# A hybrid decoder layer on one Trainium2 core: the transposed factor of a doubling inverse made by VectorE's 32x32 block transposes

## The chip, the cores and the metric

The kernel runs on one core of one Trainium2 chip. Its time is the device time of one execution in microseconds (us). The engines are named as the profile names them: PE is TensorE's matmuls and PEld its weight loads, DVE is VectorE, ACT is ScalarE, POOL is GpSimd, SP is SyncE, which here issues DMAs. Each engine executes its own instructions in program order and waits on semaphores. Everything is in 32-bit floats.

## The reference, cut to what matters

One layer for 1040 prompt tokens (16 of them learned) and 8 samples of 8 tokens: an input projection, a causal convolution, two recurrent mixers side by side (4 heads of a gated delta rule, GDN, and 8 heads of a state-space rule, SSD), an output projection with a layer norm, then a mixture of experts with a second layer norm. The part at hand is the delta rule's triangular system:

```python
m = eye + bc[..., :, None] * kk * dec * (1.0 - eye)      # unit lower triangular, per head and chunk
u_t = lax.linalg.triangular_solve(m, bc[..., None] * vc, left_side=True, lower=True)
w   = lax.linalg.triangular_solve(m, (bc * jnp.exp(gam))[..., None] * kc, left_side=True, lower=True)
```

## The kernel before

There are five stages with barriers between them. The change lies in the second, the chunk loop, which goes through nine tiles of tokens: tile 0 holds the samples and the 16 learned tokens, tiles 1 to 8 hold 128 prompt tokens each. The loop at lines 1082, 1331, 1679 and 1860 (PE, ACT, DVE, POOL) takes tiles 1 to 8 one by one; while tile `i` is prepared, the end of tile `p = i-1` (its state update, its output projection) and of tile `r = i-2` (its layer norm, its router) are done in the same turn. The order on every engine is written out by hand.

The inverse of the triangular factor is built by doubling. `at` (128 rows, 4 heads x 128 columns) is the strictly triangular matrix; a mask per level cuts out of it the blocks that join neighbouring inverted blocks of 1, 2, 4, ... rows. `X` holds the inverse so far, `XT` its transpose, `bt[level % 2]` the masked matrix of the level. It begins with `X = I - (masked at)^T` (`begin_x`) and `XT = I - masked at` (`begin_xt`), and then goes through levels 1 to 6 for tiles 1 to 8 (1 to 3 for tile 0). At level L the PE makes Y = bt^T X (`level_y`, line 881), ACT copies Y out of PSUM (`level_y`, line 1250), the PE makes Z = XT^T Y (`level_z`, line 901, in the last level with operands swapped, line 903), and DVE subtracts Z from X (`level_x`, line 1546). Heads 0, 1 and heads 2, 3 are the halves "a" and "b", each 128x256 and with semaphores of its own. After level L, X is block-diagonal with blocks of 2^(L+1) rows.

Before the change `XT` for level L (2 to 6) comes from four PE transposes of X (line 886, in `level_y` of level L) and two ACT copies (line 1256). The transposed first corner, which `begin_x` needs, comes from `prep_d`: four PE transposes of `bt[0]` into the bank YB (line 839).

Around it stand, in DVE's order of a turn: `lower` (at, and the masked corner, line 1439), `scores_a`, `u_scale` of tile p (line 1512, waits for the PE's `u_product`, lines 856 and 857), `begin_x` (1446), `values` (1474), `cb_mask`, `q_recip`, `begin_xt` (1453), `scores_b` (1468), `s_update` (1517), `cb_decay` (1501), `x1_gain` (1407), `o_scale_a` and `o_scale_b` (1524 to 1533, with a power by POOL, line 1827, between them), `level_x` of level 1, `y_sum`, `x1_add` (1413), `level_x` of level 2, `y_direct`, `y_gate`, `h_update` (1575), and so on. `cb_decay` is waited for by the PE's `ssd_inner` (921), `x1_add` by `x1_transpose` (954), `h_update` by `mix_transpose` (968), and the copy of the router's logits (1596) by the first part of `out_project` (985). POOL makes the level masks (1773), scaled keys (1759, 1760), scaled inputs (1783, 1784), `direct` (1789) and the powers.

Of the kernel before, what the change touches and what calls it, by code (L numbers as in the profile page):

```python
# [90 lines left out]
def upto(t, each):  # L91
    return sum(each(s) for s in range(t))
# [35 lines left out]
def program(nc, a):  # L128
    ctx = ExitStack()
    with ctx:  # L130
# [131 lines left out]
        with nc.Block() as block:  # L262
# [330 lines left out]
        YA, YB, ZA, ZB, G0, G1, D0, D1 = [bank[i][:, :] for i in range(8)]  # L593

        sem("q2", "eg", "relu", "dm", "qd", "kT_ps", "kk_ps", "qk_ps", "vT_ps", "cb_ps", "xT_ps", "bT_ps", "a0_ps",
            "ssk", "k_tok", "x_tok", "b_tok", "kse", "krc", "F", "kno", "kgn", "kd", "at", "a0", "x0", "xt0", "qkr", "qkm", "vt",
            "qse", "cbm", "cbd", "xdt", "xdte", "xd",
            "lv_bt", "lv_ya", "lv_yb", "lv_ysa", "lv_ysb", "lv_za", "lv_zb", "lv_xa", "lv_xb", "lv_ta", "lv_tb", "lv_xta", "lv_xtb",
            "wt_ps", "wt", "u_ps", "u", "o_ps", "s_ps", "st", "oss", "qrc", "rq", "ots1", "ots2", "ote", "opw", "ogr", "og", "on",
            "yst_ps", "yin_ps", "h_ps", "ht", "sz_ps", "y1", "y2", "y4", "y5", "yss", "yse", "ypw", "yn",  # L600
            "mx_ps", "mixo", "mixy", "out0_ps", "out1_ps", "res0", "res1", "bn", "mv", "mve", "lnp", "xg", "x1",
            "xa_ps", "xa", "xb_ps", "xb", "lg_ps", "rlog",
            "m_zero", "m_seq", "m_c", "m_w", "m_q", "z_st", "p_out", "s_out", "z_mm", "z_sg", "z_ev", "l_zb0", "l_za0", "l_zc1", "l_wo",
            "w_ps", "r_ps", "ss_m", "ss_ps", "ss_dec", "ss_new", "sm_ps")
        sem("z_s0", "z_s1", "z_w0", "z_w1")
        sem("l_cv0", "l_cv1", "l_gr", "l_xr0", "l_xr1", "x1_st0", "x1_st1")
        sem(*[f"ch_in{c}" for c in range(4)], *[f"ch_st{c}" for c in range(4)])
# [4 lines left out]
        def lx(t, level):  # L612
            return upto(t, lambda s: levels_of(s) + 1) + 1 + level

        def lt(t, level):
            return upto(t, lambda s: levels_of(s) - 1) + level

        def mk(t):
            return mask[:] if t else smask[:]
# [26 lines left out]
        with nc.Block() as block:  # L646
# [123 lines left out]
            def _(e):  # L770
# [61 lines left out]
                        last = e.transpose(G0[0:n, g * P:(g + 1) * P], c[:, 16 + g, 0:n], ident[:])  # L832
                    last.then_inc(S["bT_ps"], 1)

                def prep_d(i):
                    n = n_of(i)
                    e.wait_ge(S["a0"], i + 1)
                    for h in range(GH):
                        last = e.transpose(YB[0:n, h * P:h * P + n], bt[0][0:n, h, 0:n], ident[0:n, 0:n])
                    last.then_inc(S["a0_ps"], 1)  # L840

                def wt_product(p):
# [32 lines left out]
                def level_y(i, level):  # L875
                    n, cnt = n_of(i), lv(i, level)
                    e.wait_ge(S["lv_bt"], cnt)
                    for bY, bZ, h0, s in HALF:
                        e.wait_ge(S[f"lv_x{s}"], lx(i, level - 1))
                        for q in range(2):  # L880
                            last = e.matmul(bY[0:n, q * P:q * P + n], bt[level % 2][0:n, h0 + q, 0:n], X[0:n, h0 + q, 0:n], start=True, stop=True)  # L881
                        last.then_inc(S[f"lv_y{s}"], 1)
                    if level >= 2:
                        for bY, bZ, h0, s in HALF:
                            for q in range(2):
                                last = e.transpose(bZ[0:n, q * P:q * P + n], X[0:n, h0 + q, 0:n], ident[0:n, 0:n])
                            last.then_inc(S[f"lv_t{s}"], 1)

                def level_z(i, level):
                    n, cnt = n_of(i), lv(i, level)  # L890
                    if level == 1:
                        e.wait_ge(S["xt0"], i + 1)
                        e.wait_ge(S["qkr"], i + 1)
                        e.wait_ge(S["vt"], i + 1)
                    for bY, bZ, h0, s in HALF:
                        e.wait_ge(S[f"lv_ys{s}"], cnt)
                        if level >= 2:
                            e.wait_ge(S[f"lv_xt{s}"], lt(i, level - 1))
                        for q in range(2):
                            if level < levels_of(i):  # L900
                                last = e.matmul(bZ[0:n, q * P:q * P + n], XT[0:n, h0 + q, 0:n], ys[0:n, h0 + q, 0:n], start=True, stop=True)  # L901
                            else:
                                last = e.matmul(bZ[0:n, q * P:q * P + n], ys[0:n, h0 + q, 0:n], XT[0:n, h0 + q, 0:n], start=True, stop=True)
                        last.then_inc(S[f"lv_z{s}"], 1)
# [157 lines left out]
                gate_part(4)  # L1062
                prep_c(0)
                gate_part(4)
                prep_d(0)
                gate_part(4)
                for level in range(1, levels_of(0) + 1):
                    if level == 1:
# [13 lines left out]
                for i in range(1, NTT + 2):  # L1082
# [10 lines left out]
                        u_product(p)  # L1093
                    if prep:
                        prep_c(i)
                        prep_d(i)
                    if post and not first:
                        if prep:
                            e.wait_ge(S["x_tok"], i + 1)
# [53 lines left out]
            def _(e):  # L1153
# [177 lines left out]
                for i in range(1, NTT + 2):  # L1331
                    p, r = i - 1, i - 2
                    prep, post, tail = i < NTT, p < NTT, 0 <= r
                    first = p == 0
                    if prep:
                        keys(i)
                    if post and not first:
                        wt_copy(p)
                    if prep:
                        tokens(i)  # L1340
                    if post and not first:
                        o_squares(p)
                    if not prep:
                        if post:
                            o_normal(p)
                            mix_y(p)
                        x1_copy(r, 0)
                        x1_copy(r, 1)
                        continue
                    for level in range(1, levels_of(i) + 1):  # L1350
                        level_y(i, level)
                        if level >= 2:
                            level_t(i, level - 1)
                        if level == 1 and not first:
                            o_normal(p)
                        if level == 2:
                            if tail:
                                x1_copy(r, 0)
                        if level == 3:
                            y_squares(i)  # L1360
                            if tail:
                                x1_copy(r, 1)
                        if level == 4:
                            mix_y(p)
                            y_normal(i)
                        if i + 1 < NTT:
                            if level == 4:
                                gap(i + 1, 0, 4)
                            if level == 5:
                                gap(i + 1, 4, NH)  # L1370
                            if level == 6:
                                decay(i + 1)
                                square(i + 1)

            @block.vector
            def _(e):
# [64 lines left out]
                def begin_x(i):  # L1441
                    n = n_of(i)
                    idn = bc1(ident[0:n, 0:n], n, 2, n)
                    e.wait_ge(S["a0_ps"], i + 1)
                    for bY, bZ, h0, s in HALF:
                        e.tensor_tensor(X[0:n, h0:h0 + 2, 0:n], idn, heads(YB)[0:n, h0:h0 + 2, 0:n], ALU.subtract).then_inc(S[f"lv_x{s}"], 1)

                def begin_xt(i):
                    n = n_of(i)
# [90 lines left out]
                def level_x(i, level):  # L1540
                    n, cnt = n_of(i), lv(i, level)
                    for bY, bZ, h0, s in HALF:
                        e.wait_ge(S[f"lv_z{s}"], cnt)
                        Xd = X if level < levels_of(i) else XT
                        d = Xd[0:n, h0:h0 + 2, 0:n]
                        e.tensor_tensor(d, d, heads(bZ)[0:n, 0:2, 0:n], ALU.subtract).then_inc(S[f"lv_x{s}"], 1)  # L1546

                def y_sum(i):
                    m = m_of(i)
# [129 lines left out]
                for i in range(1, NTT + 2):  # L1679
# [46 lines left out]
                        o_scale_b(p)  # L1726
                    for level in range(1, levels_of(i) + 1):
                        level_x(i, level)
                        if level == 1:
                            y_sum(i)  # L1730
                            if tail:
                                x1_add(r)
                        if level == 2:
                            y_direct(i)
                            y_gate(i)
                            h_update(i)
                        if level == 3:
                            mix_o(p)
                            y_eps(i)
                        if level == 4 and tail:  # L1740
                            logits(r)
                        if level == 6:
                            res_half(p, 0)

            @block.gpsimd
            def _(e):
# [15 lines left out]
                def level_mask(i, level):  # L1762
# [3 lines left out]
                        if i:  # L1766
                            e.wait_ge(S["lv_yb"], lv(i - 1, levels_of(i - 1)))
                    elif level == 2:
                        e.wait_ge(S["a0_ps"], i + 1)
                        e.wait_ge(S["xt0"], i + 1)  # L1770
                    else:
                        e.wait_ge(S["lv_yb"], lv(i, level - 2))
# [775 lines left out]
```

## Time and profile before

| | |
|---|---|
| three runs | 1642.82, 1646.29, 1647.12 us (median 1646.29) |
| profiled execution | span 1641.5 us from first to last instruction; that is the time its rows add up to |
| PE busy | 1487.8 us, 91% of the span |
| DVE / ACT / POOL busy | 538.9 / 435.9 / 290.5 us |
| chunk loop, tiles 1 to 8 | from 500.4 to 906.7 us |

Busy time is summed over an engine's instructions. A matmul of 32-bit floats stands as two PE instructions and two weight loads in a trace (four calls give "x8"), a PE transpose as one. An idle time is given in brackets with the engine, tile and line whose work ended last before it was over. The profiled execution's own time outside its span is not listed; its span lies 1.3 us below the fastest of the three runs and 4.8 us below their median.

### The profile page before, as it was taken

Reading aid. Unit: us, or ns where it says so; the run is one execution under the profiler, and the core shown is the slowest. Engines: PE = TensorE matmul, PEld = TensorE weight load, DVE = VectorE, ACT = ScalarE, POOL = GpSimd, SP = SyncE. Lnnn points to the kernel's source line nnn. Section 1 sums busy time; section 2 is a strip of 40 time slices with the busy share of each in tenths; the row PEclk is TensorE's granted clock in tenths of the full one; section 3 lists DMA queues with packets and bytes.
Section 4 is the critical chain, followed back from the end, with each engine's and each line's share of the span. In section 5 each row is a group of like instructions: output and inputs, shape, how many; then the busy total and the mean of one; then the engine's idle time right before and its main releaser. Section 6 shows DMA issues by size and latency. Waiting matters only on the chain. (4 is left out here: it accounts for less than half of the span.)

```text
span 1641.5 us, 34661 instructions
## 1 busy us (share of the span) xinstructions
PE 1487.8 (91%) x14240; PEld 979.1 (60%) x14240; DVE 538.9 (33%) x1270; ACT 435.9 (27%) x1227; POOL 290.5 (18%) x250
## 2 busy tenths in 40 slices
PE   8999999989998999999999857999999999999950
PEld 4666666657566677777777433566666655555530
DVE  2445544413325544455444360111111111111106
ACT  2211111131123344434443100222222222222224
POOL 0000000002124333343333001111111111111115
PEclk9999999989998999999999977999999999999985
DMA  7332233242316122221221187999999999999975
GB/s 257 87 94 70 67 81 81 55 147 82 108 63 247 33 78 103 88 99 46 78 84 40 64 350 275 350 384 375 380 377 371 384 368 384 385 378 382 381 265 217
DMA packets 120115, 334.71 MB, mean 204 GB/s; under 512 B 42808, under 2 KB 72424, under 8 KB 92648
## 3 DMA queue, kind: packets, MB, share of 16 engines
q1 hardware_dynamic: 111160, 306.88, 50.4%
q0 software_dynamic: 7728, 22.29, 5.8%
q10 hardware_dynamic: 1152, 4.52, 0.7%
q8 instruction: 49, 0.80, 0.2%
q14 instruction: 26, 0.21, 0.0%
HBM read 290.37 MB, written 48.14 MB: 206 GB/s over the span
## 5 line engine op out<-in xcount | busy, mean ns | idle before, releaser
L2191 PE MATMUL bank<-sb_arena 128*32 128x256 f32 x6336 | 357.3, 386 | 12.9 <-DMA sb_arena<-w 11.8
L398 PE MATMUL bank<-sb_arena 128*128 128x368 f32 x1056 | 330.6, 476 | 6.7 <-DMA sb_arena<-xT 6.7
L2191 PEld LDWEIGHTS bank<-sb_arena 128*32 128x32 f32 x6336 | 205.1, 112 | 153.9 <-DMA sb_arena<-w 13.8
L398 PEld LDWEIGHTS bank<-sb_arena 128*128 128x128 f32 x1056 | 201.7, 191 | 133.5 <-DMA sb_arena<-w_conv 6.7
L2214 PE MATMUL bank<-sb_arena 128*32 128x256 f32 x3168 | 177.1, 379 | 2.0 <-DMA sb_arena<-w 1.0
L2214 PEld LDWEIGHTS bank<-sb_arena 128*32 128x32 f32 x3168 | 102.7, 110 | 70.7 <-issue 2.5
L985 PE MATMUL bank<-sb_arena 128*128 128x512 f32 (+1 forms) x288 | 131.2, 595 | 6.3 <-DVE sb_rlog L1596 5.0
L2157 POOL DMA_INDIRECT d_acc<-sb_arena,sb_oidx x32 | 46.2, 1444 | 472.1 <-ACT sb_arena L2280 472.1
L2330 DVE SCALAR_TENSOR_TENSOR sb_arena<-sb_arena,bank 128x128 f32<-128x128 f32 x99 | 28.6, 288 | 297.3 <-ACT sb_arena L2266 297.3
L2266 ACT ACTIVATE sb_arena<-bank 128x128 f32<-128x128 f32 x99 | 27.5, 278 | 353.6 <-PE bank L2191 353.6
L782 PE MATMUL bank<-sb_arena 128*128 128x384 f32 (+1 forms) x288 | 96.5, 488 | 7.7 <-PEq L151 7.7
L1546 DVE TENSOR_TENSOR sb_arena<-sb_arena,bank 128x256 f32<-128x256 f32 (+1 forms) x102 | 41.2, 412 | 152.7 <-PE bank L901 99.0
L985 PEld LDWEIGHTS bank<-sb_arena 128*128 128x128 f32 (+1 forms) x288 | 49.8, 184 | 58.8 <-issue 57.1
L782 PEld LDWEIGHTS bank<-sb_arena 128*128 128x128 f32 x288 | 54.5, 195 | 42.8 <-issue 13.5
L470 DVE SCALAR_TENSOR_TENSOR sb_arena<-sb_arena 128x1040 f32<-128x1040 f32 x60 | 78.1, 1302 | 2.1
L1773 POOL TENSOR_TENSOR sb_arena<-sb_arena,sb_mask 128x512 f32<-128x512 f32 x48 | 73.4, 1537 | 14.4 <-DVE sb_arena L1453 5.5
L1813 POOL TENSOR_TENSOR sb_arena<-sb_arena 128x64 f32<-128x64 f32 x4 | 1.2, 320 | 394.1 <-ACT sb_arena L1180 364.8
L881 PE MATMUL bank<-sb_arena 128*128 128x128 f32 (+1 forms) x408 | 57.5, 287 | 14.8 <-DVE sb_arena L1546 14.1
L881 PEld LDWEIGHTS bank<-sb_arena 128*128 128x128 f32 (+1 forms) x408 | 53.9, 200 | 25.5 <-issue 23.6
L1250 ACT ACTIVATE sb_arena<-bank 128x256 f32<-128x256 f32 (+1 forms) x102 | 38.7, 380 | 114.3 <-PE bank L881 111.5
L2321 DVE TENSOR_SCALAR sb_idx<-sb_slot 96x1 int32 x35 | 5.2, 149 | 169.5 <-PE bank L2181 169.0
L466 DVE TENSOR_SCALAR sb_arena<-sb_arena 128x1040 f32<-128x1040 f32 x20 | 16.5, 823 | 129.8 <-ACT sb_arena L333 129.8
(346 smaller groups left out, 1750.0 us busy)
## 6 DMA issues: line engine op xcount, KB each, us to landing
sb_arena<-w SPq DMA_DIRECT2D x204, 1024.0 KB, 30.5
sb_arena<-w_conv SPq DMA_DIRECT2D x28, 512.0 KB, 4.7
sb_arena<-d_conv SPq DMA_DIRECT2D x7, 1792.0 KB, 7.3
d_conv<-sb_arena SPq DMA_DIRECT2D x22, 512.0 KB, 3.3
sb_arena<-d_gam SPq DMA_DIRECT2D x8, 768.0 KB, 4.1
d_x<-sb_arena SPq DMA_DIRECT2D x9, 512.0 KB, 2.6
sb_arena<-xT ACTq DMA_DIRECT2D x8, 552.0 KB, 9.6
sb_arena<-w_out SPq DMA_DIRECT2D x8, 512.0 KB, 7.0
```

The costliest lines, as they stand in the source:

```text
L398: last = e.matmul(bank[3 * r + s][:, 0:TN], wring[n % NV][:, k, :], xT[:, k, TN * s:TN * s + TN], start=(k == 0), stop=(k == KT - 1))
L470: e.scalar_tensor_tensor(aP, raw[r][:, i:i + TP], convw[:, n, i:i + 1], aP, ALU.mult, ALU.add)
L782: mm = e.matmul((D0, D1)[j % 2][:, 0:c1 - c0], gw[m % NSLOT][:, k, :], xT[:, k, c0:c1], start=(k == 0), stop=(k == KT - 1))
L881: last = e.matmul(bY[0:n, q * P:q * P + n], bt[level % 2][0:n, h0 + q, 0:n], X[0:n, h0 + q, 0:n], start=True, stop=True)
L985: last = e.matmul((D0, D1)[half][0:m, :], mixT[:, k, 0:m], wo[:, k, half * 512:(half + 1) * 512], start=(k == 0), stop=(k == KT - 1))
L1250: e.activation(ys[0:n, h0:h0 + 2, 0:n], heads(bY)[0:n, 0:2, 0:n], ACT.Copy).then_inc(S[f"lv_ys{s}"], 1)
L1546: e.tensor_tensor(d, d, heads(bZ)[0:n, 0:2, 0:n], ALU.subtract).then_inc(S[f"lv_x{s}"], 1)
L1773: e.tensor_tensor(bt[level % 2][0:n, :, 0:n], at[0:n, :, 0:n], bc1(mk(i)[0:n, LV + level, 0:n], n, GH, n), ALU.mult).then_inc(S["lv_bt"], 1)
L2157: e.indirect_dma_start(a["d_acc"], bass.IndirectOffsetOnAxis(ap=oidx[:, 0:1], axis=0), eo[0:BLK], None, compute_op=ALU.add).then_inc(S["e_ ...
L2191: mm = e.matmul(bank[r][j * CG:(j + 1) * CG, 0:2 * P], xgT[:, k, g * CG:(g + 1) * CG], w13[s][quarter_of(j, r)][:, k, :], start=(k == 0), ...
L2214: mm = e.matmul(bank[6 + r % 2][j * CG:(j + 1) * CG, 0:256], h, w2[s][c // 2][:, k, (c % 2) * 256:(c % 2 + 1) * 256], start=(k == 0), stop ...
L2330: e.scalar_tensor_tensor(hm[:, r, :], th[:, r, :], 1.0, bank[r][:, 0:P], ALU.add, ALU.mult).then_inc(S["e_s"], 1)
```

## The change

For tiles 1 to 8 the transposes of levels two to five leave the PE: X consists there of blocks of at most 32 rows, and VectorE's transpose, which turns every 32x32 block of its operand in place, gives the transpose of the whole. `level_flip` writes `XT` from X right behind `level_x` of levels 1 to 4, one 128x256 instruction for each half; the ACT copies and the four PE transposes of these levels are gone. The factor for level 6 (blocks of 64 rows) is still made by PE and ACT. The first corner is turned by one 128x512 VectorE transpose from `bt[0]` into X in `begin_x`, `prep_d` is left only for tile 0 (`sample_corner`), and the two subtractions of `begin_x` now read X in SBUF and no longer the bank YB. Some unused semaphore names are gone.

```diff
+        def by_pe(t, level):
+            return t == 0 or level == levels_of(t)
...
+        def lf(t, level):
+            return (t - 1) * (levels_of(1) - 2) + level
...
-                def prep_d(i):
-                    n = n_of(i)
-                    e.wait_ge(S["a0"], i + 1)
+                def sample_corner():
+                    e.wait_ge(S["a0"], 1)
...
-                    if level >= 2:
+                    if level >= 2 and by_pe(i, level):
                         for bY, bZ, h0, s in HALF:
                             for q in range(2):
                                 last = e.transpose(bZ[0:n, q * P:q * P + n], X[0:n, h0 + q, 0:n], ident[0:n, 0:n])
...
-                        if level >= 2:
+                        if level >= 2 and by_pe(i, level):
                             e.wait_ge(S[f"lv_xt{s}"], lt(i, level - 1))
+                        elif level >= 2:
+                            e.wait_ge(S[f"lv_f{s}"], lf(i, level - 1))
...
                     if prep:
                         prep_c(i)
-                        prep_d(i)
...
-                        if level >= 2:
+                        if level >= 2 and by_pe(i, level):
                             level_t(i, level - 1)
...
-                    e.wait_ge(S["a0_ps"], i + 1)
+                    if i == 0:
+                        e.wait_ge(S["a0_ps"], 1)
+                    else:
+                        e.wait_ge(S["a0"], i + 1)
+                        e.transpose(X.rearrange("p h n -> p (h n)"), bt[0].rearrange("p h n -> p (h n)")).then_inc(S["flip0"], 1)
+                        e.wait_ge(S["flip0"], i)
                     for bY, bZ, h0, s in HALF:
-                        e.tensor_tensor(X[0:n, h0:h0 + 2, 0:n], idn, heads(YB)[0:n, h0:h0 + 2, 0:n], ALU.subtract).then_inc(S[f"lv_x{s}"], 1)
+                        corner = heads(YB)[0:n, h0:h0 + 2, 0:n] if i == 0 else X[0:n, h0:h0 + 2, 0:n]
+                        e.tensor_tensor(X[0:n, h0:h0 + 2, 0:n], idn, corner, ALU.subtract).then_inc(S[f"lv_x{s}"], 1)
...
+                def level_flip(i, level):
+                    for bY, bZ, h0, s in HALF:
+                        e.wait_ge(S[f"lv_x{s}"], lx(i, level))
+                        e.transpose(XT[:, h0:h0 + 2, :].rearrange("p h n -> p (h n)"),
+                                    X[:, h0:h0 + 2, :].rearrange("p h n -> p (h n)")).then_inc(S[f"lv_f{s}"], 1)
...
                         level_x(i, level)
+                        if not by_pe(i, level) and not by_pe(i, level + 1):
+                            level_flip(i, level)
                         if level == 1:
                             y_sum(i)
...
-                        e.wait_ge(S["a0_ps"], i + 1)
+                        if i == 0:
+                            e.wait_ge(S["a0_ps"], 1)
+                        else:
+                            e.wait_ge(S["flip0"], i)
                         e.wait_ge(S["xt0"], i + 1)
```

What stands in DVE's queue of one full turn (a tile from 2 to 8) from `u_scale` to `values`, before the change:

```order
L1512 TENSOR_TENSOR sb_arena<-bank,sb_arena 128x512
L1446 TENSOR_TENSOR sb_arena<-sb_ident,bank 128x256 x2
L1474 TENSOR_TENSOR sb_arena<-bank,sb_arena 128x512
L1492 TENSOR_TENSOR sb_arena<-bank,sb_mask 128x256
L1493 TENSOR_SCALAR sb_arena<-bank 128x4
```

and the same place of the changed kernel:

```order
L1524 TENSOR_TENSOR sb_arena<-bank,sb_arena 128x512
L1454 STREAM_TRANSPOSE sb_arena<-sb_arena 128x512
L1458 TENSOR_TENSOR sb_arena<-sb_ident,sb_arena 128x256 x2
L1486 TENSOR_TENSOR sb_arena<-bank,sb_arena 128x512
L1504 TENSOR_TENSOR sb_arena<-bank,sb_mask 128x256
```

One instruction is added ahead of the two subtractions, and their second operand moves from `bank` (PSUM) to `sb_arena` (SBUF).

DVE's queue from `level_x` of level 1 to `level_x` of level 3, before (1546 is `level_x`, 1554 and 1557 `y_sum`, 1413 `x1_add`, 1564 `y_direct`, 1570 `y_gate`, 1575 `h_update`):

```order
L1546 TENSOR_TENSOR sb_arena<-sb_arena,bank 128x256 x2
L1554 TENSOR_TENSOR sb_arena<-bank,sb_coef 128x512
L1557 TENSOR_TENSOR sb_arena<-sb_arena,bank 128x512
L1413 SCALAR_TENSOR_TENSOR sb_arena<-sb_arena,sb_lnrow 128x1024
L1546 TENSOR_TENSOR sb_arena<-sb_arena,bank 128x256 x2
L1564 TENSOR_TENSOR sb_arena<-sb_arena 128x512
L1570 TENSOR_TENSOR sb_arena<-sb_arena,bank 128x512
L1575 SCALAR_TENSOR_TENSOR sb_arena<-sb_arena,sb_gend,bank 128x64 x8
L1546 TENSOR_TENSOR sb_arena<-sb_arena,bank 128x256 x2
```

and in the changed kernel (1558 is `level_x`, 1563 `level_flip`, 1419 `x1_add`, 1593 `h_update`):

```order
L1558 TENSOR_TENSOR sb_arena<-sb_arena,bank 128x256 x2
L1563 STREAM_TRANSPOSE sb_arena<-sb_arena 128x256 x2
L1572 TENSOR_TENSOR sb_arena<-bank,sb_coef 128x512
L1575 TENSOR_TENSOR sb_arena<-sb_arena,bank 128x512
L1419 SCALAR_TENSOR_TENSOR sb_arena<-sb_arena,sb_lnrow 128x1024
L1558 TENSOR_TENSOR sb_arena<-sb_arena,bank 128x256 x2
L1563 STREAM_TRANSPOSE sb_arena<-sb_arena 128x256 x2
L1582 TENSOR_TENSOR sb_arena<-sb_arena 128x512
L1588 TENSOR_TENSOR sb_arena<-sb_arena,bank 128x512
L1593 SCALAR_TENSOR_TENSOR sb_arena<-sb_arena,sb_gend,bank 128x64 x8
L1558 TENSOR_TENSOR sb_arena<-sb_arena,bank 128x256 x2
```

Two transposes stand behind each `level_x`, ahead of what the PE's next fillers wait for. The same pair stands behind `level_x` of level 3 and of level 4, there ahead of the copy of the logits.

The PE's queue from `level_y` of level 1 to `level_z` of level 2, before (921 is `ssd_inner`, 886 the transposes, 954 `x1_transpose`):

```order
L881 MATMUL bank<-sb_arena 128x128 x4
L911 MATMUL bank<-sb_arena 128x256 x2
L901 MATMUL bank<-sb_arena 128x128 x4
L921 MATMUL bank<-sb_arena 128x64 x8
L881 MATMUL bank<-sb_arena 128x128 x4
L886 MATMUL bank<-sb_ident,sb_arena 128x128 x4
L954 MATMUL bank<-sb_ident,sb_arena 128x128 x4
L901 MATMUL bank<-sb_arena 128x128 x4
```

and in the changed kernel (886 is now `level_y`, 961 `x1_transpose`, 908 `level_z`):

```order
L886 MATMUL bank<-sb_arena 128x128 x4
L918 MATMUL bank<-sb_arena 128x256 x2
L908 MATMUL bank<-sb_arena 128x128 x4
L928 MATMUL bank<-sb_arena 128x64 x8
L886 MATMUL bank<-sb_arena 128x128 x4
L961 MATMUL bank<-sb_ident,sb_arena 128x128 x4
L908 MATMUL bank<-sb_arena 128x128 x4
```

The four transposes between `level_y` and the next filler are gone; the fillers keep their places.

## Rows read from the trace of the kernel before

**Rows 1.** The page: busy time of the engines.

```profile
PE 1487.8 (91%) x14240; PEld 979.1 (60%) x14240; DVE 538.9 (33%) x1270; ACT 435.9 (27%) x1227; POOL 290.5 (18%) x250
```

**Rows 2.** Windows of whole turns: tiles 2, 5 and 8, with granted clock.

```profile
549.70:599.30 49.60, 45.46 (x303) 36.05 (x303) 25.42 (x62) 21.90 (x73) 19.68 (x17) 1.00 0.22 75
...
700.30:752.90 52.60, 48.69 (x303) 39.35 (x302) 25.66 (x62) 22.55 (x73) 19.70 (x17) 0.94 0.22 81
...
853.90:906.70 52.80, 48.90 (x305) 39.57 (x304) 25.66 (x62) 16.66 (x58) 19.70 (x17) 0.94 0.09 31
```

**Rows 3.** Waits of PE's matmuls, 549 to 907 us: total, times, longest.

```profile
PE bank L881 <- DVE sb_arena L1546: 14.1, 7, 2.0
PE bank L985 <- DVE sb_rlog L1596: 5.0, 7, 0.7
PE bank L954 <- DVE sb_arena L1413: 4.2, 5, 1.3
```

**Rows 4.** Timeline of DVE, tile 4, last row tile 5: start, duration, engine, line.

```profile
656.47 0.69 DVE L1512 TENSOR_TENSOR sb_arena<-bank,sb_arena 128x512 f32<-128x512 f32 x1 [1.31 <-PE bank L857]
657.56 0.75 DVE L1446 TENSOR_TENSOR sb_arena<-sb_ident,bank 128x256 f32<-128x256 f32 x2 [0.40 <-PE bank L839]
658.23 0.68 DVE L1474 TENSOR_TENSOR sb_arena<-bank,sb_arena 128x512 f32<-128x512 f32 x1
...
659.44 0.99 DVE L1453 TENSOR_TENSOR sb_arena<-sb_ident,sb_arena 128x512 f32<-128x512 f32 x1
...
666.84 0.74 DVE L1546 TENSOR_TENSOR sb_arena<-sb_arena,bank 128x256 f32<-128x256 f32 x2
...
668.88 1.28 DVE L1413 SCALAR_TENSOR_TENSOR sb_arena<-sb_arena,sb_lnrow 128x1024 f32<-128x1024 f32 x1
...
676.07 0.87 DVE L1546 TENSOR_TENSOR sb_arena<-sb_arena,bank 128x256 f32<-128x256 f32 x2 [0.37 <-PE bank L901]
...
728.68 0.87 DVE L1546 TENSOR_TENSOR sb_arena<-sb_arena,bank 128x256 f32<-128x256 f32 x2 [0.79 <-PE bank L901]
```

**Rows 5.** Timeline of PE, tile 4: level 2 and level 3.

```profile
667.39 1.58 PE L881 MATMUL bank<-sb_arena 128*128 128x128 f32 x8 [2.02 <-DVE sb_arena L1546]
...
670.31 1.09 PE L954 MATMUL bank<-sb_ident,sb_arena 128*128 128x128 f32 x4 [0.49 <-DVE sb_arena L1413]
...
674.34 0.60 PE L886 MATMUL bank<-sb_ident,sb_arena 128*128 128x128 f32 x4
674.78 0.60 PE L954 MATMUL bank<-sb_ident,sb_arena 128*128 128x128 f32 x4
```

**Rows 6.** Timeline of POOL, tile 4: scaled keys, scaled inputs, level masks.

```profile
656.84 1.03 POOL L1760 TENSOR_TENSOR sb_arena<-sb_arena,sb_coef 128x512 f32<-128x512 f32 x1
657.84 1.04 POOL L1783 TENSOR_TENSOR sb_arena<-sb_arena,sb_coef 128x512 f32<-128x512 f32 x1
658.84 1.04 POOL L1784 TENSOR_TENSOR sb_arena<-sb_arena,sb_coef 128x512 f32<-128x512 f32 x1
...
666.86 1.26 POOL L1773 TENSOR_TENSOR sb_arena<-sb_arena,sb_mask 128x512 f32<-128x512 f32 x1
...
669.06 2.23 POOL L1773 TENSOR_TENSOR sb_arena<-sb_arena,sb_mask 128x512 f32<-128x512 f32 x1
```

**Rows 7.** Timeline, tile 1: POOL's and DVE's instructions that read two SBUF tensors.

```profile
510.82 1.58 POOL L1773 TENSOR_TENSOR sb_arena<-sb_arena,sb_mask 128x512 f32<-128x512 f32 x1 [0.69 <-DVE sb_arena L1453]
511.20 3.19 DVE L1501 TENSOR_TENSOR sb_arena<-sb_arena 128x512 f32<-128x512 f32 x2
512.37 1.49 POOL L1789 TENSOR_TENSOR sb_arena<-sb_arena 128x512 f32<-128x512 f32 x1
513.81 1.72 POOL L1773 TENSOR_TENSOR sb_arena<-sb_arena,sb_mask 128x512 f32<-128x512 f32 x1
```

**Rows 8.** Windows of 2 us, tiles 4 and 5: granted clock is the number 0.50 to 1.00.

```profile
668.00:670.00 2.00, 1.82 (x9) 1.42 (x8) 1.90 (x3) 1.39 (x5) 2.00 (x3) 0.50 0.00 0
...
722.00:724.00 2.00, 2.00 (x11) 2.00 (x11) 0.55 (x2) 0.60 (x1) 0.02 (x1) 0.50 1.04 416
```

More of the change, by code:

```diff
@@ L595, in program @@
         sem("q2", "eg", "relu", "dm", "qd", "kT_ps", "kk_ps", "qk_ps", "vT_ps", "cb_ps", "xT_ps", "bT_ps", "a0_ps",
-            "ssk", "k_tok", "x_tok", "b_tok", "kse", "krc", "F", "kno", "kgn", "kd", "at", "a0", "x0", "xt0", "qkr", "qkm", "vt",
+            "ssk", "k_tok", "x_tok", "b_tok", "kse", "krc", "F", "kno", "kgn", "kd", "at", "a0", "xt0", "qkr", "qkm", "vt",
             "qse", "cbm", "cbd", "xdt", "xdte", "xd",
-            "lv_bt", "lv_ya", "lv_yb", "lv_ysa", "lv_ysb", "lv_za", "lv_zb", "lv_xa", "lv_xb", "lv_ta", "lv_tb", "lv_xta", "lv_xtb",
-            "wt_ps", "wt", "u_ps", "u", "o_ps", "s_ps", "st", "oss", "qrc", "rq", "ots1", "ots2", "ote", "opw", "ogr", "og", "on",
+            "lv_bt", "lv_ya", "lv_yb", "lv_ysa", "lv_ysb", "lv_za", "lv_zb", "lv_xa", "lv_xb", "lv_ta", "lv_tb", "lv_xta", "lv_xtb", "flip0", "lv_fa", "lv_fb",
+            "wt_ps", "wt", "u_ps", "u", "o_ps", "s_ps", "st", "oss", "qrc", "rq", "ots1", "ote", "opw", "og", "on",
             "yst_ps", "yin_ps", "h_ps", "ht", "sz_ps", "y1", "y2", "y4", "y5", "yss", "yse", "ypw", "yn",
@@ L602, in program @@
             "xa_ps", "xa", "xb_ps", "xb", "lg_ps", "rlog",
-            "m_zero", "m_seq", "m_c", "m_w", "m_q", "z_st", "p_out", "s_out", "z_mm", "z_sg", "z_ev", "l_zb0", "l_za0", "l_zc1", "l_wo",
-            "w_ps", "r_ps", "ss_m", "ss_ps", "ss_dec", "ss_new", "sm_ps")
+            "m_zero", "m_seq", "m_c", "m_w", "m_q", "z_st", "p_out", "z_mm", "z_sg", "z_ev", "l_zb0", "l_za0", "l_zc1", "l_wo",
+            "w_ps", "r_ps", "ss_m", "ss_ps", "ss_dec", "ss_new")
         sem("z_s0", "z_s1", "z_w0", "z_w1")
@@ L613, in lx @@
             return upto(t, lambda s: levels_of(s) + 1) + 1 + level
+        def by_pe(t, level):
+            return t == 0 or level == levels_of(t)
         def lt(t, level):
-            return upto(t, lambda s: levels_of(s) - 1) + level
+            return level if t == 0 else levels_of(0) - 1 + t
+        def lf(t, level):
+            return (t - 1) * (levels_of(1) - 2) + level
         def mk(t):
@@ L833, in prep_c @@
                     last.then_inc(S["bT_ps"], 1)
-                def prep_d(i):
-                    n = n_of(i)
-                    e.wait_ge(S["a0"], i + 1)
+                def sample_corner():
+                    e.wait_ge(S["a0"], 1)
                     for h in range(GH):
-                        last = e.transpose(YB[0:n, h * P:h * P + n], bt[0][0:n, h, 0:n], ident[0:n, 0:n])
+                        last = e.transpose(YB[0:T0, h * P:h * P + T0], bt[0][0:T0, h, 0:T0], ident[0:T0, 0:T0])
                     last.then_inc(S["a0_ps"], 1)
@@ L1064, in _ @@
                 gate_part(4)
-                prep_d(0)
+                sample_corner()
                 gate_part(4)
```

## Prediction

> **What bounds the kernel now.** I read the page first: the PE is busy for 91% of the span, DVE for 33% [rows 1]. By that alone the change looks like a gift: it takes work from the busy engine and gives it to one that idles for two thirds of the time. Such a share is a mean over stages, so next come the windows turn by turn. A full turn of the chunk loop (tiles 2 to 8) takes 49.6 to 52.8 us, with the PE busy for 45 to 49 of them and DVE for 25 [rows 2]. The PE is the bound of most of a turn, but not of all of it. The waits of the PE's matmuls say where it is not: in each of the seven full turns level 2's first product waits 2.0 us for `level_x` (14.1 us in all), the output projection 0.7 us for the copy of the logits (5.0 us), and in five of them `x1_transpose` waits for `x1_add` (4.2 us) [rows 3]. All three are waits for DVE. The timeline of DVE shows why: `u_scale` starts when the PE has made u, and from there to `level_x` of level 1 (656.47 to 667.58 us) DVE has a long queue to work off, with nothing between that the PE could shorten except the 0.40 us in which `begin_x` waits for the very transposes that are removed [rows 4]. After that, `x1_add` ends at 670.16 and the PE's transposes of it start at 670.31 [rows 4, 5]. So in the first half of a turn the PE waits for DVE, in the second half DVE for the PE. The question is in which half the new DVE instructions stand.
>
> **What is removed.** Per turn 20 PE transposes. Four of them take 0.44 us (674.34 to 674.78, start to start) [rows 5], so 2.2 us a turn and 17.6 us in eight turns at full clock. Eight ACT copies per turn go too; no wait of the PE for them is among its long ones [rows 3], and ACT is busy for only 22 us of a turn [rows 2], so I count nothing for them.
>
> **What is added.** One 128x512 and eight 128x256 transposes on DVE per turn. No row shows a transpose on DVE. The nearest rows are DVE instructions of the same shapes: 0.69 us for 128x512, and two of 128x256 in 0.74 us, about 0.66 when the next follows at once [rows 4]. I take these, since all stream their free elements through the same engine. From below the cost could be half of it; from above twice.
> The Trainium skill's page "VectorE: DVE Perf Modes", section "The three transpose paths", gives 311 ns for 128x128 in 16 bits. Estimated from it with the difference of our two shapes (0.27 us for 256 elements), 128x256 would be about 0.44 us and 128x512 about 0.71; the sum would stay as it is.
>
> **The corner (step 1).** Before, DVE waited 0.40 us and took 0.75 us for the two subtractions [rows 4]. Now it turns the corner at once (0.69 us, from about 657.1 to 657.8), then waits for that to be complete, and subtracts. The subtractions now read two SBUF tensors. What that does beside POOL can be read in tile 1: two such instructions of 128x512 took 3.19 us there instead of twice 0.69, while POOL's, which also read two SBUF tensors, took 1.49 and 1.72 us; from the starts (511.20, 512.37, 513.81) they went one after another in turns, each waiting for the other's to end [rows 7]. `begin_x` did not feel this, its second operand being in PSUM. In its new form it falls into POOL's unbroken row of keys and inputs (656.84, 657.84, 658.84, each 1.03 us) [rows 6]. The first half slips in near 657.87 and ends at 658.24, POOL's next runs to 659.27, the second half ends at 659.64. `values` then starts at about 659.6 instead of 658.23: 1.4 later. `begin_xt`, which took 0.99 us because of the same contention [rows 4], now finds POOL done and gives 0.3 back. Step 1: +1.1 us on the queue that ends in `level_x` of level 1. The 0.44 us of `prep_d` bring nothing, as the PE only waits longer: 2.0+1.1+0.44, about 3.6 us.
> The page "SBUF — State Buffer" of the Trainium skill, section "Who interferes with whom", has a rule that speaks against this edit: a DVE instruction with two SBUF inputs and a GpSimd one that reads SBUF exclude each other, one with a single SBUF input does not contend. By that rule, and the trace agrees, the subtractions pay and the transposes do not; it lowers the chance of the dear case below.
>
> **Level 1's flips (step 2).** Two transposes, 0.66 us, ahead of `y_sum` and `x1_add`. `x1_add` would start at 668.88+1.1+0.66 = 670.64. POOL's mask of level 4, which started at 669.06 behind it and lost 1 us to it (2.23 instead of 1.26) [rows 6], moves by 1.1 only, to 670.16, and is now first: `x1_add` waits until 671.4 and ends at 672.7 instead of 670.16. So the PE passes `x1_transpose` 2.5 us later than before, after a second wait of some 3 us. The removed transposes of level 2 have nothing to give here.
>
> **Levels 2 to 5 (steps 3 to 5).** Level 2's flips (0.66) stand ahead of `y_direct`, `y_gate` and `h_update`; DVE had 0.37 us to spare before `level_x` of level 3 in tile 4, 0.79 in tile 5 [rows 4]. In tile 4's pattern DVE is 0.66-0.37 = 0.3 late, of which I let `mix_transpose` hide half: +0.15. In tile 5's the PE gains its 0.44. Level 4's flips stand ahead of the logits, for which the PE already waits: +0.66-0.44 = +0.2. Level 5 has no such wait: -0.44.
>
> **Sum of a turn.** 2.5+0.15+0.2-0.44 = 2.4 us in the five turns like tile 4, 2.5-0.44+0.2-0.44 = 1.8 in the two like tile 5: 15.6 us. Tile 1 has neither `u_scale` nor `x1_add`, but its own contention; its changes of either sign are under 1 us and I leave them at zero.
>
> **The clock (step 6).** After the 2.02 us wait the granted clock of TensorE fell to 0.50, the 1.2 GHz level, in tile 4 for some 4 us, in tile 5 beyond 724 us [rows 8]. Tiles 5 and 8 have a mean of 0.94 and last 52.6 and 52.8 us, against 49.6 to 50.7 for the rest [rows 2]: the long stretch costs 2.1 us. With waits of 3.6 and 3 us close together I expect it in most turns: between nothing and (seven turns at 1.8 plus five times 2.1) 23.1 in all. I take 20.5 us of the span between 15.6 and 23.1. The span becomes 1662.0 from 1641.5; the median of the runs lies 4.8 us above that span, so 1667 us.
>
> **The rivals.**
> (a) The subtractions find POOL's gaps, and no contention is added. For it: only a queued POOL instruction can stop them. Against: there is no gap from 656.84 to 659.88 [rows 6]. Step 1 is then 0.25, step 2 ends at 0.9, a turn costs 0.8, and with some clock the whole 8 us: 1654 us.
> (b) A transpose costs twice a plain instruction, or waits for POOL too. Then the corner takes 1.2 us and misses its slot (+1.0), and three pairs cost 0.54 more each: 2.6 us a turn more, 18 in all, 1685 us. For it: no row excludes it. Against: only that all other DVE rows go by element count.
> (c) Half-price transposes without contention: step 1 is zero, each pair 0.33, a turn about -0.2: no difference, 1645 us. Against: no two-tensor row is that fast.
> (d) The other side: the PE is the bound throughout. Then all 17.6 us come back, 1629 us. For it: PE busy 45 to 49 of 50 us. It decides if DVE reaches `level_x` of level 1 at least 2.0 us before it does now, so that the PE no longer waits there; the change lengthens that queue, which speaks against it.
>
> **How the numbers follow.** Forecast as summed 0.50, (a) 0.18, (b) 0.15, (c) 0.10, (d) 0.07. Slower are the forecast, (a) and (b): 0.83; the same (c), 0.10; faster (d), 0.07. A difference under 0.3% (5 us) can't be told from none. The predicted time is the forecast's, 1667. The forecast's own range is 1660 to 1673. Down to 1648 it takes in (a) and the edge of (c), up to 1688 it takes in (b); (d) and most of (c) are left out.
>
> **What would show it.** Step 1: the two subtractions of `begin_x` together over 1.3 us, `values` about 1 us later after `u_scale`. Step 2: the wait of level 2's product for `level_x` grows from 2.0 to over 3 us, that of `x1_transpose` for `x1_add` to 2 us and more, `x1_add` longer than 1.28 us. Steps 3 to 5: waits of the PE for `h_update`, and 1.4 us for the logits. Step 6: more turns with a mean clock of 0.94 or less. I am wrong if transposes take under 0.3 us, if the subtractions stay at 0.75 a pair, or if the PE's wait at level 2 shrinks.

## The result: slower, 1670.5 against 1645.8 us

| | before | after |
|---|---|---|
| median of four runs each | 1645.78 us (1642.82 to 1647.12) | 1670.53 us (1668.87 to 1671.42) |
| ratio, 95% interval | | 1.0158 (1.014 to 1.0176) |
| span of the profiled execution | 1641.5 us | 1668.3 us |
| first full turn to last (tiles 2 to 8, six turns) | 549.75 to 853.93 us, 50.7 a turn | 547.28 to 877.14 us, 55.0 a turn |

The forecast was 1667 us. The page of the changed kernel shows what was moved, as [rows 1] of before: the PE has less work, DVE 42 us more, ACT 19 us less, and the span is 27 us longer. Of the 17.6 us of transposes only 4.9 are gone from the PE's busy time, as it ran more of its work at the low clock (a mean of 0.90 in the six turns above, where it was 0.97).

```profile
span 1668.3 us, 34349 instructions
PE 1482.9 (89%) x14080; PEld 975.9 (58%) x14080; DVE 580.5 (35%) x1342; ACT 417.0 (25%) x1163; POOL 287.5 (17%) x250
```

The windows of turns, tiles 1, 2 and 4, answer to [rows 2] (columns: length, busy time of PE, PEld, DVE, ACT, POOL, granted clock, share and GB/s of DMA). Tile 1 is shorter than before (47.9 us against 49.3), the full turns are 3.9 to 6.0 us longer (those of tiles 5 and 8, which had the long low clock before, only 2), and their mean clock is 0.88 to 0.91 where it was 0.94 to 1.00:

```profile
499.39:547.28 47.89, 41.99 (x210) 29.05 (x210) 24.47 (x55) 16.39 (x51) 18.51 (x15) 0.89 0.56 210
547.28:602.91 55.63, 48.22 (x284) 38.08 (x283) 31.60 (x71) 19.71 (x65) 18.74 (x17) 0.88 0.20 67
658.32:712.88 54.56, 47.13 (x284) 38.00 (x283) 30.40 (x71) 20.14 (x65) 19.20 (x17) 0.91 0.20 78
```

The waits of the PE's matmuls, 545 to 935 us, answer to [rows 3] (961 is now `x1_transpose`, 886 `level_y`, 992 `out_project`, 928 `ssd_inner`, 870 `o_product`):

```profile
PE bank L961 <- DVE sb_arena L1419: 18.0, 7, 2.6
PE bank L886 <- DVE sb_arena L1558: 12.1, 7, 2.0
PE bank L992 <- DVE sb_rlog L1614: 9.6, 7, 1.4
PE bank L928 <- DVE sb_arena L1513: 9.1, 7, 1.7
PE bank L870 <- ACT sb_arena L1226: 3.3, 7, 0.5
```

The waits for DVE in [rows 3] were 23 us; here they are 49 us (the last row is a wait for ACT). Now the same turn as in [rows 4]: DVE of tile 4, from `u_scale` (1524) over the corner's transpose (1454), the two subtractions (1458), `values` (1486) and `begin_xt` (1465) to `level_x` of level 1 (1558), its flips (1563) and `x1_add` (1419):

```profile
665.21 0.69 DVE L1524 TENSOR_TENSOR sb_arena<-bank,sb_arena 128x512 f32<-128x512 f32 x1 [1.31 <-PE bank L862]
665.81 0.70 DVE L1454 STREAM_TRANSPOSE sb_arena<-sb_arena 128x512 f32<-128x512 f32 x1
666.55 1.61 DVE L1458 TENSOR_TENSOR sb_arena<-sb_ident,sb_arena 128x256 f32<-128x256 f32 x2
668.08 0.68 DVE L1486 TENSOR_TENSOR sb_arena<-bank,sb_arena 128x512 f32<-128x512 f32 x1
...
669.29 0.66 DVE L1465 TENSOR_TENSOR sb_arena<-sb_ident,sb_arena 128x512 f32<-128x512 f32 x1
...
676.35 0.74 DVE L1558 TENSOR_TENSOR sb_arena<-sb_arena,bank 128x256 f32<-128x256 f32 x2
677.01 0.76 DVE L1563 STREAM_TRANSPOSE sb_arena<-sb_arena 128x256 f32<-128x256 f32 x2
...
679.06 2.32 DVE L1419 SCALAR_TENSOR_TENSOR sb_arena<-sb_arena,sb_lnrow 128x1024 f32<-128x1024 f32 x1
```

and POOL there, as [rows 6]: keys (1780), inputs (1806, 1807), and the mask of level 4 (1796), which `x1_add` now runs into from behind:

```profile
665.59 1.03 POOL L1780 TENSOR_TENSOR sb_arena<-sb_arena,sb_coef 128x512 f32<-128x512 f32 x1
666.58 1.29 POOL L1806 TENSOR_TENSOR sb_arena<-sb_arena,sb_coef 128x512 f32<-128x512 f32 x1
667.84 1.22 POOL L1807 TENSOR_TENSOR sb_arena<-sb_arena,sb_coef 128x512 f32<-128x512 f32 x1
...
679.03 1.26 POOL L1796 TENSOR_TENSOR sb_arena<-sb_arena,sb_mask 128x512 f32<-128x512 f32 x1 [0.43 <-PE bank L886]
```

The PE of this turn, as [rows 5]: `ssd_inner`, `level_y` of level 2, `x1_transpose`, `out_project`.

```profile
672.88 2.00 PE L928 MATMUL bank<-sb_arena 128*128 128x64 f32 x16 [1.00 <-DVE sb_arena L1513]
676.90 2.05 PE L886 MATMUL bank<-sb_arena 128*128 128x128 f32 x8 [2.02 <-DVE sb_arena L1558]
681.52 1.09 PE L961 MATMUL bank<-sb_ident,sb_arena 128*128 128x128 f32 x4 [2.57 <-DVE sb_arena L1419]
...
695.06 2.81 PE L992 MATMUL bank<-sb_arena 128*128 128x512 f32 x6 [1.37 <-DVE sb_rlog L1614]
```

From the start of `u_scale` to that of `x1_transpose` it was 13.84 us (656.47 to 670.31) and is 16.31 (665.21 to 681.52). The granted clock of this turn in windows of 2 us, as [rows 8]; it is 0.50 in all four windows between the two shown, so the 1.2 GHz level lasts some 10 us, where it lasted some 4 before:

```profile
676.00:678.00 2.00, 1.09 (x5) 1.13 (x6) 2.00 (x6) 1.14 (x4) 2.00 (x3) 0.70 0.00 0
...
686.00:688.00 2.00, 2.00 (x14) 1.82 (x13) 1.80 (x8) 0.43 (x2) 0.00 (x0) 0.74 0.00 0
```

What a transpose costs, which no row of before had: all 64 of the flips and the eight of the corners, minimum, median and maximum in ns.

```profile
L1563 DVE STREAM_TRANSPOSE sb_arena<-sb_arena x64: 395/418/441, 514.5 to 913.1; 128x256 f32<-128x256 f32 x64
L1454 DVE STREAM_TRANSPOSE sb_arena<-sb_arena x8: 701/702/703, 504.7 to 884.6; 128x512 f32<-128x512 f32 x8
```

### The profile page after: what moved, and what is told of

Same layout as the page of the kernel before. It is cut to its first block and busy times, and to the rows that moved or that the text cites. A ratio compares the mean times of both kernels' runs of the same rounds, so it can differ in the third digit from the quotient of the medians.

```text
span 1668.3 us, 34349 instructions
## 1 busy us (share of the span) xinstructions
PE 1482.9 (89%) x14080; PEld 975.9 (58%) x14080; DVE 580.5 (35%) x1342; ACT 417.0 (25%) x1163; POOL 287.5 (17%) x250
## 5 line engine op out<-in xcount | busy, mean ns | idle before, releaser
L992 PEld LDWEIGHTS bank<-sb_arena 128*128 128x128 f32 (+1 forms) x288 | 49.8, 184 | 63.6 <-issue 61.7
L886 PE MATMUL bank<-sb_arena 128*128 128x128 f32 (+1 forms) x408 | 62.8, 303 | 13.4 <-DVE sb_arena L1558 12.1
L886 PEld LDWEIGHTS bank<-sb_arena 128*128 128x128 f32 (+1 forms) x408 | 59.4, 217 | 25.3 <-issue 22.7
L1796 POOL TENSOR_TENSOR sb_arena<-sb_arena,sb_mask 128x512 f32<-128x512 f32 x48 | 67.6, 1415 | 23.2 <-DVE sb_arena L1465 11.8
```

Of the source, the lines that this page charges most:

```text
L992: last = e.matmul((D0, D1)[half][0:m, :], mixT[:, k, 0:m], wo[:, k, half * 512:(half + 1) * 512], start=(k == 0), stop=(k == KT - 1))
L1796: e.tensor_tensor(bt[level % 2][0:n, :, 0:n], at[0:n, :, 0:n], bc1(mk(i)[0:n, LV + level, 0:n], n, GH, n), ALU.mult).then_inc(S["lv_bt"], 1)
```

## The experiments

Times are medians; ratios are to runs of the kernel before on the same chip (medians of 1643.7 to 1645.7 us), with 95% intervals. "Less than the change" is against its 1670.53 us; where the chip is another one, that difference is uncertain by the 2 us between these medians. The theory is the one of the prediction: the new instructions cost by what is queued behind them on DVE in the half of a turn where the PE waits for DVE. Rivals: the contention does not exist, DVE's added time costs wherever it stands, the clock is the whole loss.

### levels_only: the corner goes back to the PE

```diff
-                def sample_corner():
+                def corner(i):
...
                         prep_c(i)
+                        corner(i)
...
-                        e.transpose(X.rearrange("p h n -> p (h n)"), bt[0].rearrange("p h n -> p (h n)")).then_inc(S["flip0"], 1)
+                    e.wait_ge(S["a0_ps"], i + 1)
```

> Only VectorE's flips for levels 2 to 5; the first corner goes through the PE as before. If the corner costs what the trace of the change shows (values 1.1 to 2.0 us later after u_scale, 0.3 given back by begin_xt, and no PE time gained), this kernel is 1 to 1.5 us a turn below the change: about 1661 us (1657 to 1664). If the flips of the levels make all of the loss and the corner none, it stays at 1670. If nearly all is the contention of the two subtractions, it is at 1646 or below.

Measured: 1660.97 us, ratio 1.0098 (1.0081 to 1.0115), as expected. The flips of the levels make 16 of the 25 us. `x1_add` takes 1.98 us in the median here, so the flips alone push it behind POOL's mask in most turns.

### corner_only: the levels go back to PE and ACT

```diff
-            return t == 0 or level == levels_of(t)
+            return t == 0 or level in (2, 3, 4, 5, 6)
```

> Only the first corner by VectorE (one 128x512 transpose and two subtractions that read SBUF); the factors of levels 2 to 5 by PE and ACT as before. My theory: the queue up to level_x of level 1 is 1 us longer, x1_add falls behind POOL's mask and adds 0.5 to 1, so about +1.5 to 2 us a turn: 1658 us (1653 to 1662). If the corner is harmless because the PE idles there anyway: 1646. The two halves of the change together should make a bit more or less than the 24.7 us of the whole, as both lengthen the low clock.

Measured: 1652.32 us, ratio 1.0041 (1.0027 to 1.0056): +7.6 us, just under the expected 1653 to 1662 but clear. `x1_add` stays at 1.28 us, so the 0.5 to 1 us that I had counted on the mask was wrong for this half alone. The halves add up: 16.3 and 7.6 are 23.9 of 24.7 us.

### corner_psum: the corner's transpose writes PSUM

```diff
-                        e.transpose(X.rearrange("p h n -> p (h n)"), bt[0].rearrange("p h n -> p (h n)")).then_inc(S["flip0"], 1)
+                        e.transpose(YB, bt[0].rearrange("p h n -> p (h n)")).then_inc(S["flip0"], 1)
...
-                        corner = heads(YB)[0:n, h0:h0 + 2, 0:n] if i == 0 else X[0:n, h0:h0 + 2, 0:n]
+                        corner = heads(YB)[0:n, h0:h0 + 2, 0:n]
```

> The changed kernel with one edit: the corner's transpose writes the bank YB in PSUM and the two subtractions read it there, as before. Same instructions on DVE, but no subtraction with two SBUF inputs. If the exclusion between such instructions and POOL's makes them slow, they take 0.75 us a pair again (not 1.6 to 2.5), and the kernel gains some 0.9 us in four turns and 1.8 in three, less the 0.3 that begin_xt gave back: 4 to 8 us, about 1664. If they are slow for another reason (the wait for the transpose, X as in-place operand), nothing changes: 1670.

Measured: 1660.03 us, ratio 1.0085 (1.0069 to 1.0102), 10.5 us less than the change, more than the 4 to 8 expected. DVE in the same turn of this kernel (661.88: the two subtractions):

```profile
661.13 0.72 DVE L1454 STREAM_TRANSPOSE bank<-sb_arena 128x512 f32<-128x512 f32 x1
661.88 0.75 DVE L1458 TENSOR_TENSOR sb_arena<-sb_ident,bank 128x256 f32<-128x256 f32 x2
662.55 0.68 DVE L1486 TENSOR_TENSOR sb_arena<-bank,sb_arena 128x512 f32<-128x512 f32 x1
```

The pair is back at 0.75 us, with the same wait for the transpose ahead of it. That isolates the second SBUF operand. The time equals that of levels_only within the intervals: a corner by VectorE costs no more than one by the PE here once its subtractions do not meet POOL.

### flips_late: the same instructions, another order

```diff
-                        if not by_pe(i, level) and not by_pe(i, level + 1):
+                        if level in (2, 3):
                             level_flip(i, level)
                         if level == 1:
                             y_sum(i)
                             if tail:
                                 x1_add(r)
+                            level_flip(i, level)
...
-                        if level == 4 and tail:
-                            logits(r)
+                        if level == 4:
+                            if tail:
+                                logits(r)
+                            level_flip(i, level)
```

> The changed kernel with the same instructions in another order on VectorE: level 1's flips stand behind x1_add and level 4's behind the copy of the logits; nothing else moves. If the flips cost by what is queued behind them, x1_add starts 0.7 us earlier, ahead of POOL's mask again in most turns (1.3 us instead of 2.3), and the wait for the logits falls from 1.4 to 0.7 us: 1.5 to 2.3 us a turn, so 10 to 16 us less than the change's 1670.5, about 1658. If DVE's added time as such were the loss, the order would change nothing: 1670.

Measured: 1652.33 us, ratio 1.0044 (1.0032 to 1.0056): 18.2 us less than the change, more than the 10 to 16 expected, with not one instruction less. `x1_add` of tiles 0 to 7, and the PE's waits in the chunk loop of this kernel:

```profile
L1419 DVE SCALAR_TENSOR_TENSOR sb_arena<-sb_arena,sb_lnrow x8: 1270/1279/1285, 566.0 to 920.4; 128x1024 f32<-128x1024 f32 x7, 64x1024 f32<-64x1024 f32 x1
```

```profile
PE bank L961 <- DVE sb_arena L1419: 8.4, 7, 1.8
PE bank L992 <- DVE sb_rlog L1614: 5.0, 7, 0.7
```

`x1_add` takes 1.28 us in every turn again, its wait is 8.4 instead of 18.0 us, and that for the logits is what it was before the change. DVE's added time as such is not the loss. The run moves both pairs of flips at once, so it does not say what each is worth.

### clock_held: the PE kept busy in its two waits

```diff
+                        if level == 2 and tail:
+                            idle_products(e, YA, 2)
                         level_y(i, level)
...
                             e.wait_ge(S["qse"], i + 1)
+                            idle_products(e, ZA, 3)
                             x1_transpose(r, 0)
```

> The changed kernel with idle products of the PE placed in its two waits of level 2 (two of 0.86 us ahead of level_y, three ahead of x1_transpose, into banks that are free there). They compute nothing that is used. If the low granted clock behind the two waits costs 1.5 to 2.1 us in every full turn, the clock stays at 1.00, and the kernel gains 9 to 14 us: about 1658. If the clock is a by-product that costs little because the PE waits for DVE there anyway, it gains under 4 us: 1667 or more; if the idle products last longer than the waits it becomes slower.

Measured: 1663.88 us, ratio 1.0109 (1.0078 to 1.0139), 6.6 us less than the change: between the two expectations. The windows of the turns of tiles 4 and 5, one of 2 us in tile 4's turn, and the PE in that turn:

```profile
652.44:706.29 53.85, 49.79 (x293) 36.95 (x292) 29.67 (x71) 20.18 (x65) 19.17 (x17) 0.97 0.21 79
706.29:758.46 52.17, 48.10 (x294) 36.38 (x292) 29.68 (x71) 20.18 (x65) 19.17 (x17) 1.00 0.22 81
```

```profile
688.00:690.00 2.00, 2.00 (x3) 0.67 (x2) 0.00 (x0) 0.00 (x0) 0.00 (x0) 0.50 0.88 366
```

```profile
671.01 1.13 PE L886 MATMUL bank<-sb_arena 128*128 128x128 f32 x8 [0.25 <-DVE sb_arena L1561]
...
680.77 0.63 PE L975 MATMUL bank<-sb_ident,sb_arena 128*128 128x128 f32 x4 [0.61 <-issue]
...
686.78 3.44 PE L992 MATMUL bank<-sb_arena 128*128 128x512 f32 x4 [1.37 <-DVE sb_rlog L1617]
```

In tile 4 the mean clock is 0.97 instead of 0.91, and the products behind the first two waits run at full speed. Two things take part of that back. The PE waits 0.6 us ahead of `mix_transpose` (975), where it did not before; the profile names no releaser, but the code waits there for `h_update`, whose last instruction ends at 680.68: DVE's queue with level 2's flips, the case that the prediction gave to turns at full clock. And behind the wait of 1.37 us for the logits, into which no idle product was placed, the clock fell to 0.50 after all, in the output projection of tiles 4, 6 and 7; in tile 3 it fell behind the wait of 1.72 us for `cb_decay`. Tile 5's turn had no low clock: it took 52.17 us, where the change took 54.6. So the 6.6 us are less than the low clock costs: in this turn holding it gave 2.4 us.

### late_psum, and late_psum_clock

Both repairs (corner_psum and flips_late) in one kernel, and then with two idle products ahead of level 2 as well.

> The changed kernel with both repairs: the corner's transpose goes to PSUM, and the flips of levels 1 and 4 stand behind x1_add and the logits. Alone they gave back 10.5 and 18.2 us of the 24.7. If they are two separate causes, together they give 25 to 29 us: 1642 to 1646, level with the kernel before or a little below. If both act only through x1_add falling behind POOL's mask (so that one of them suffices), together they give little more than the larger: 1650 to 1652.

> The same with two idle products of the PE ahead of level 2, as in the kernel before, where they gave 6 us: 1637 to 1640 if the two repairs are additive. It should stay above hybrid_clock's 1631, because the flips of levels 1 to 3 bring nothing where the PE waits for DVE. If it comes out below 1631, the flips in the first half are worth something after all.

Measured: 1643.35 us, ratio 0.9999 (0.9984 to 1.0014), and 1635.76 us, ratio 0.9949 (0.9928 to 0.9969), the second 1 us under the expected range. The first is 27.2 us below the change (26 by the ratios, as this chip ran the kernel before 2 us faster), where the two repairs alone gave 10.5 and 18.2: two causes that add for the most part, and between them they are as large as the whole loss. What is left of the change is a draw, which is a gain and a loss: hybrid below keeps VectorE's flips for levels 4 and 5 alone and has the ratio 0.9964, so the corner and the flips for levels 2 and 3 still cost some 6 us, although they relieve the PE of twelve transposes a turn.

### hybrid, before_clock, hybrid_clock: the other half of the turn

hybrid takes VectorE's flips for the factors of levels 4 and 5 alone (behind `level_x` of level 3, and behind the logits in level 4), while the corner and levels 2 and 3 go through the PE as before; before_clock is the kernel before with two idle products; hybrid_clock has both. Of their edits, cut to one place each, hybrid's against the changed kernel and before_clock's against the kernel before:

```diff
-            return t == 0 or level == levels_of(t)
+            return t == 0 or level in (2, 3, 6)
```

```diff
+                        if level == 2 and tail:
+                            idle_products(e, YA, 2)
                         level_y(i, level)
```

> The kernel before with VectorE's flips for levels 4 and 5 alone (level 4's behind the logits); corner and levels 2 and 3 through the PE as before. In this half of a turn the PE is the bound and DVE idles. By my theory the eight PE transposes there are worth their 0.88 us a turn: 6 to 7 us below before, 1638. If DVE transposes hurt wherever they stand, it is at or above 1646.

> The kernel before with two idle products of the PE (0.86 us each) in its 2.0 us wait at level 2, computing nothing that is used. If the low clock behind that wait is worth 0.7 us in five turns and 2.5 to 3 us in two, the clock stays at 1.00 and it gains 5 to 9 us: 1638. If the clock falls anyway or the time is not on the path: 1645.

> Both of the last two: flips by VectorE for levels 4 and 5 alone and the two idle products ahead of level 2. They act in different halves of a turn, so they should add: 1631 us, faster than both kernels. If one of them is nothing, it equals the other.

Measured: hybrid 1639.02 us, ratio 0.9964 (0.9952 to 0.9975); before_clock 1639.46 us, 0.9969 (0.9958 to 0.998); hybrid_clock 1631.36 us, 0.9916 (0.99 to 0.9932). All as expected. The windows of the turns of tiles 4 and 5 in before_clock, and of tile 4's in hybrid_clock:

```profile
648.94:699.21 50.27, 47.70 (x308) 37.53 (x307) 25.61 (x62) 22.32 (x73) 19.71 (x17) 1.00 0.22 85
699.21:749.47 50.26, 47.69 (x307) 37.53 (x306) 25.60 (x62) 22.33 (x73) 19.71 (x17) 1.00 0.22 84
```

```profile
646.77:696.16 49.39, 46.82 (x300) 36.66 (x299) 26.84 (x66) 21.21 (x69) 19.71 (x17) 1.00 0.23 86
```

Tile 4's turn is 0.88 us shorter in hybrid_clock than in before_clock, at the same clock: the eight transposes at 0.11 us. The medians differ by 8.1 us. hybrid_clock is faster than the kernel before and than the changed one. The 6.7 us of hybrid alone are not all transposes: its turn of tile 4 ran at 1.00 with no idle product (49.38 us), where the kernel before had 0.97.

## Why the prediction came out

The direction and the mechanism were right, and the total nearly (20.7 us forecast, 24.7 measured). Where the PE waits was right in part, and two sizes were not. By its steps:

- **Price of a transpose.** Taken from instructions of the same shape (0.69 us, and 0.74 for two of 128x256), measured 0.702 and 0.76 for two. That removes rivals (b) and (c).
- **Step 1, the corner.** The exclusion with POOL was right and isolated by corner_psum. Its size was not one number: in four of the seven full turns the pair took 1.61 us, in tiles 3 and 7 2.52 and 2.54. There POOL's first inputs kept their 1.04 us (in tile 4 they took 1.29), so the first subtraction lost the slot and waited for that instruction. In tile 2 it waited for both of POOL's inputs, and the pair took 2.85. I had put one timing on all turns. `level_x` of level 1, counted from `u_scale`, came 0.8 us later in the four turns, 1.7 in tiles 3 and 7 and 2.2 in tile 2; the 1.1 forecast is near the mean of these (1.2) and true of none. The 0.3 us that `begin_xt` gives back came (0.66 instead of 0.99). So rival (a) falls. Where the PE waits was wrong as well: not 3.6 us ahead of level 2 but 2.02 there, 1.00 for `cb_decay` and 0.47 ahead of `o_product` (for ACT), 3.5 together in tile 4. Over the seven turns the wait ahead of level 2 even shrank, from 14.1 to 12.1 us, which the prediction had named as a sign of being wrong: the lost time stood at earlier waits.
- **Step 2, level 1's flips.** `x1_add` takes 2.32 us, and in the four turns like tile 4 `x1_transpose` comes 2.47 us later, as worked out (2.5). In tiles 3 and 7 it comes 0.9 us later still, in tile 2 1.4. flips_late and levels_only confirm that the flips put `x1_add` behind POOL's mask.
- **Steps 3 to 5.** The wait for the logits is 1.37 us (1.4 forecast), and level 2's flips hurt only at full clock, as clock_held shows; in the changed kernel no wait for `h_update` is listed, so the 0.15 us had nothing to stand for. That the last levels give back 0.44 us each was tested by hybrid_clock against before_clock: two such levels give 0.88 us in tile 4's turn.
- **Step 6, the clock.** Mis-sized: I took a value between no and all turns with the long low stretch. All seven had it, and longer than any before. The price of 2.1 us holds where it can be read: tile 5's turn took 52.60 us before and 50.26 with the clock held (before_clock), 54.6 after the change and 52.17 with the clock held (clock_held, where `x1_add` is also 0.45 us shorter). At an even clock the change thus costs this turn 1.9 us, where the prediction gave such a turn 1.8. With the stretch in all seven turns the sum is 23.1, and with the 0.9, 0.9 and 1.4 us of step 2 26.3; the seven windows grew by 27.8. Tile 1, left at zero, gained 1.4 us; it has neither `x1_add` nor the logits. That makes 24.9, against 24.7 by the medians and 26.8 by the two profiled spans; what makes up the rest is not known, so the close match with the medians is in part luck.
- **Rival (d)** is true of the second half of a turn alone, where hybrid takes its gain.

What stays open is who wins the slot. In tile 4 the pair starts at 666.55 and POOL's inputs at 666.58, and the pair goes first; in tile 3 it is 611.13 and 611.15, and POOL goes first (the two rows below, DVE and POOL). In tile 2 the pair starts 0.19 us ahead of POOL's inputs, while POOL's keys still run, and has to let both inputs pass (the last four rows, the pair and then POOL). The other kernels with this corner lose the slot in other tiles as well: 2, 3 and 5 in corner_only, 2 and 5 in flips_late, 2, 3 and 7 in clock_held. No run was made to shift the one against the other.

```profile
611.13 2.52 DVE L1458 TENSOR_TENSOR sb_arena<-sb_ident,sb_arena 128x256 f32<-128x256 f32 x2
```

```profile
611.15 1.04 POOL L1806 TENSOR_TENSOR sb_arena<-sb_arena,sb_coef 128x512 f32<-128x512 f32 x1
```

```profile
555.57 2.85 DVE L1458 TENSOR_TENSOR sb_arena<-sb_ident,sb_arena 128x256 f32<-128x256 f32 x2
```

```profile
554.76 1.03 POOL L1780 TENSOR_TENSOR sb_arena<-sb_arena,sb_coef 128x512 f32<-128x512 f32 x1
555.76 1.04 POOL L1806 TENSOR_TENSOR sb_arena<-sb_arena,sb_coef 128x512 f32<-128x512 f32 x1
556.76 1.04 POOL L1807 TENSOR_TENSOR sb_arena<-sb_arena,sb_coef 128x512 f32<-128x512 f32 x1
```

## What to carry to other kernels

Before moving work from the engine that is 91% busy to one that is 33% busy, look for the stretches in which the busy one waits for the idle one: there a moved instruction delays whatever stands behind it in the queue, and the removed one gives nothing. Put a helper instruction behind those that another engine waits for, and move work only in the stretches where the receiving engine idles. When an operand moves from PSUM to SBUF, ask who else reads SBUF on the same path: here that one operand cost 10.5 us. And when the PE is kept busy in one wait to hold its clock, look at the waits behind it: in clock_held the clock fell at the next one.

## What the runs showed of the hardware

- VectorE's 32x32 block transpose of 32-bit floats costs what an elementwise instruction of the same shape does here (418 and about 690 ns): 418 ns for 128x256 and 702 for 128x512, and 0.72 us for 128x512 into PSUM. It stood beside POOL's instructions without growing: the 64 of 128x256 took 441 ns at most.
- The exclusion of two-SBUF-operand instructions on DVE and POOL works both ways: POOL's inputs took 1.29 and 1.22 us in tile 4 instead of 1.04. Two DVE instructions of 0.42 us became 1.61, 2.52 or, in tile 2, 2.85. They need not take turns: in tile 2 two POOL instructions of 1.04 us, which started later, went ahead of the first of the two DVE instructions.
- Two PE products that compute nothing, placed into a wait of 2.0 us, kept the granted clock at 1.00, the 2.4 GHz level, through the turns of tiles 4 and 5, and made the kernel before 5 to 6 us faster. In the changed kernel, where a wait of 1.37 us was left without them, the clock fell to 0.50 behind it in tile 4.
